# Forget gates of the first block: heads on the partitions, and the sum over tokens by a scan

## The diff under test

The weights of the gates (128 x 8) are now stationary and x moves, 256 columns: 24 products a layer into one bank, heads on the partitions. ScalarE's Abs adds the bias itself, reading the bank. VectorE adds the bias and takes the minimum with 0 in one instruction, behind Abs. The products for the sums over tokens are gone; `tensor_tensor_scan` along the row of 256 tokens on 8 partitions adds the minimum and subtracts the logarithm, and a negated copy is made from its result; both stand in VectorE's list behind the low part of the weights of the second `gate_a`. The bias is loaded as 8 x 2.

```diff
-    k.lf, k.lf2 = k.sb(m, "log_forget", [P, NB, HEADS]), k.sb(m, "log_forget_t", [P, NB, HEADS])
+    k.lf, k.lf2 = k.sb(m, "forget_min", [HEADS, S]), k.sb(m, "forget_soft", [HEADS, S])
     k.cT, k.ncT = k.sb(m, "cum_forget", [HEADS, S]), k.sb(m, "neg_cum_forget", [HEADS, S])
-    k.wf, k.bf = k.sb(m, "w_forget", [P, L1 * KT * HEADS]), k.sb(m, "b_forget", [P, L1 * HEADS])
+    k.wf, k.bf = k.sb(m, "w_forget", [P, L1 * KT * HEADS]), k.sb(m, "b_forget", [HEADS, L1])
...
 def pe_forget(k, pe, l):
-    for b in range(NB):
-        out = empty(k, pe, 2 + b, ("f_bias", l, b))
-        pe.wait_ge(*k.s.at("wf_lo"))
-        for j in range(KT):
-            i = mm3(pe, out[:, 0:HEADS], k.x[:, j, b * P:(b + 1) * P],
-                    k.wf_x[:, (l * KT + j) * HEADS:(l * KT + j + 1) * HEADS], j == 0, j == KT - 1)
-        i.then_inc(*k.s.up("f_logit", l, b))
-
-
-def pe_forget_sum(k, pe, l):
-    out = empty(k, pe, 3, ("cum", l))[0:HEADS]
-    pe.wait_ge(*k.s.at("log_f", l))
-    mm(pe, out[:, 0:128], k.lf[:, 0, :], k.con("upto"), True, True)
-    mm(pe, out[:, 128:256], k.lf[:, 0, :], k.con("ones"), False)
-    mm(pe, out[:, 128:256], k.lf[:, 1, :], k.con("upto"), False, True).then_inc(*k.s.up("cum_sum", l))
+    out = empty(k, pe, 2, ("f_soft", l, 0), ("f_min", l))[0:HEADS, 0:S]
+    pe.wait_ge(*k.s.at("wf_lo"))
+    for j in range(KT):
+        i = mm3(pe, out, k.wf_x[:, (l * KT + j) * HEADS:(l * KT + j + 1) * HEADS], k.x[:, j, :], j == 0, j == KT - 1)
+    i.then_inc(*k.s.up("f_logit", l))
 
 
 def act_forget(k, act, l):
-    x, y = k.lf[:, :, :], k.lf2[:, :, :]
+    y = k.lf2[:, :]
     act.preload_act_table_set(EXP_AND_LN)
-    act.wait_ge(*k.s.at("f_bias", l, 1))
-    act.activation(y, x, ACT.Abs).then_inc(*k.s.up("f_soft", l, 0))
+    act.wait_ge(*k.s.at("loaded_bf"))
+    act.wait_ge(*k.s.at("f_logit", l))
+    act.activation(y, k.bank[2][0:HEADS, 0:S], ACT.Abs, bias=k.bf[:, l:l + 1]).then_inc(*k.s.up("f_soft", l, 0))
     act.wait_ge(*k.s.at("f_soft", l, 0))
     act.activation(y, y, ACT.Exp, scale=-1.0).then_inc(*k.s.up("f_soft", l, 1))
     act.wait_ge(*k.s.at("f_soft", l, 1))
-    act.activation(y, y, ACT.Ln, bias=k.eps(1.0)).then_inc(*k.s.up("f_soft", l, 2))
+    act.activation(y, y, ACT.Ln, bias=k.eps(1.0)[0:HEADS]).then_inc(*k.s.up("f_soft", l, 2))
 
 
 def dve_forget(k, dve, l):
-    for b in range(NB):
-        dve.wait_ge(*k.s.at("f_logit", l, b))
-        dve.tensor_tensor(k.lf[:, b, :], k.bank[2 + b][:, 0:HEADS], k.bf[:, l * HEADS:(l + 1) * HEADS], ALU.add) \
-            .then_inc(*k.s.up("f_bias", l, b))
-
-
-def dve_forget_log(k, dve, l):
+    dve.wait_ge(*k.s.at("f_soft", l, 0))
+    dve.tensor_scalar(k.lf[:, :], k.bank[2][0:HEADS, 0:S], k.bf[:, l:l + 1], 0.0, ALU.add, ALU.min) \
+        .then_inc(*k.s.up("f_min", l))
+
+
+def dve_forget_sum(k, dve, l):
+
+    dve.wait_ge(*k.s.at("f_min", l))
     dve.wait_ge(*k.s.at("f_soft", l, 2))
-    dve.scalar_tensor_tensor(out=k.lf[:, :, :], in0=k.lf[:, :, :], scalar=0.0, in1=k.lf2[:, :, :], op0=ALU.min,
-                             op1=ALU.subtract).then_inc(*k.s.up("log_f", l))
-
-
-def dve_forget_sum(k, dve, l):
-    dve.wait_ge(*k.s.at("cum_sum", l))
-    dve.tensor_copy(k.cT[:, :], k.bank[3][0:HEADS, 0:S]).then_inc(*k.s.up("pos_cum", l))
-    dve.tensor_scalar(k.ncT[:, :], k.bank[3][0:HEADS, 0:S], -1.0, None, ALU.mult).then_inc(*k.s.up("cum", l))
+    dve.tensor_tensor_scan(k.cT[:, :], k.lf[:, :], k.lf2[:, :], 0.0, ALU.add, ALU.subtract).then_inc(*k.s.up("pos_cum", l))
+    dve.wait_ge(*k.s.at("pos_cum", l))
+    dve.tensor_scalar(k.ncT[:, :], k.cT[:, :], -1.0, None, ALU.mult).then_inc(*k.s.up("cum", l))
     dve.wait_ge(*k.s.at("cum", l))
...
     for what, n in TWO:
...
         else:
             pe_gate(k, pe, l, 2, n, what == "gate_b")
-    pe_forget_sum(k, pe, l)
     pe_merge(k, pe, l, 2)
...
         elif what == "gate_a":
             lo(k, dve)
-            if n == 0:
-                dve_forget_log(k, dve, l)
-    dve_forget_sum(k, dve, l)
+            if n == 1:
+                dve_forget_sum(k, dve, l)
     dve_merge(k, dve, l, 2)
...
-    act.dma_start(k.bf[:, :], k.aps["b_forget_rows"]).then_inc(*k.s.landed("loaded_bf"))
+    act.dma_start(k.bf[:, :], k.aps["b_forget"]).then_inc(*k.s.landed("loaded_bf"))
```

More of the change, by code:

```diff
@@ L24 @@
 TOGETHER = {
-    "vector_forget": ("f_bias", "log_f", "pos_cum", "cum"),
+    "vector_forget": ("f_min", "pos_cum", "cum"),
     "vector_rwkv_in": ("shifted", "mixed", "low_a", "head_std_max", "head_numbers", "kk", "k_scale", "k_made", "b_made",
@@ L83, in matmul @@
         return self
-    transpose = activation = tensor_tensor = tensor_scalar = scalar_tensor_tensor = matmul
+    tensor_tensor_scan = transpose = activation = tensor_tensor = tensor_scalar = scalar_tensor_tensor = matmul
     tensor_copy = tensor_reduce = reciprocal = memset = dma_start = drain = wait_ge = then_inc = matmul
@@ L3442, in small_inputs @@
         "w_forget": np.ascontiguousarray(wf.reshape(P, -1)),
-        "b_forget_rows": np.ascontiguousarray(np.broadcast_to(inputs["b_forget"].reshape(1, -1), (P, L1 * HEADS))),
+        "b_forget": np.ascontiguousarray(inputs["b_forget"].T),
         "sgu_w_spatial": np.ascontiguousarray(inputs["sgu_w_sp_2"][0].transpose(2, 0, 1)),
```

## The program it belongs to

```python
proj = _rmsnorm(h, mix_pre_g[l]) @ w_in[l]      # f_logit: 8 of its columns
log_f = jax.nn.log_sigmoid((f_logit + b_forget[l]).astype(jnp.float32)).transpose(0, 2, 1)
# in _forgetting_attention:
c = lax.cumsum(log_f.astype(jnp.float32), axis=2)
...
z = jnp.einsum('bhqd,bhkd->bhqk', qb, k).astype(jnp.float32) * scale
z = z + cb[..., :, None] - c[..., None, :]
```

## Where the time went without the edit

| | before |
|---|---|
| median of 3 runs | 3310.6 us (3306.49 to 3313.3) |
| the profiled execution's own time | 3313.89 us |
| its span | 3312.1 us |
| mean granted TensorE clock | 0.944 |
| TensorE (PE) busy | 3056.4 us, 92% of the span |
| VectorE (DVE) busy | 1768.4 us, 53% |
| ScalarE (ACT) busy | 1438.5 us, 43% |
| chain that ended last, by engine | PE 80%, DVE 9%, ACT 6%, issue 2% |

### Its profile

One profiled execution on the slowest core, in us unless ns is written; L12 is line 12 of the kernel. 1 busy time (PEld: TensorE's weight loads), 2 busy tenths in 40 slices (PEclk: granted clock), 3 DMA queues, 4 the chain that ended last, 5 costly groups with the idle time before them and its releaser, 6 DMA issues.

```text
span 3312.1 us, 53914 instructions
## 1 busy us (share of the span) xinstructions
PE 3056.4 (92%) x23632; PEld 2817.4 (85%) x23632; DVE 1768.4 (53%) x2119; ACT 1438.5 (43%) x1822; POOL 177.9 (5%) x220
## 2 busy tenths in 40 slices
PE   6999899999999899999999999989799999685798
PEld 6998898999989889989898999978798988473787
DVE  4554555455555555455556555466755553435655
ACT  4454654444454554444454444444314442321344
POOL 0000100000000100010000000000200000703000
PEclk9999999999999999999999999989799997676899
DMA  5553344555543345555544555543103543110353
GB/s 210 189 185 109 127 140 166 186 183 179 190 153 141 115 141 178 190 208 187 204 170 160 180 189 178 188 144 140 40 5 132 187 178 128 63 39 13 115 178 140
DMA packets 69090, 492.73 MB, mean 149 GB/s; under 512 B 7933, under 2 KB 9373, under 8 KB 9846
## 3 DMA queue, kind: packets, MB, share of 16 engines
q1 hardware_dynamic: 63936, 464.74, 39.3%
q10 hardware_dynamic: 4922, 24.55, 2.0%
HBM read 488.17 MB, written 1.06 MB: 148 GB/s over the span
## 4 chain that ended last, share of the span: by engine, by line
PE 80%; DVE 9%; ACT 6%; issue 2%; POOL 1%; DMA 1%; PEld 0%; PEldq 0%; ACTq 0%; DVEq 0%; SPq 0%; POOLq 0%
PE bank L104 51%; PE acc L104 28%; DVE weights_lo L318 2%; ACT weights_hi L117 2%; DVE tmp L670 1%; DVE h L663 1%; POOL hgrn_pairs_q L3103 1%; DVE h L678 1%; PEld acc L104 0%; PE acc L992 0%; ACT b_x_hi L117 0%; ACT b_att_w_by_query L982 0%; ACT L1060 0%; DVE b_x_lo L502 0%; DMA weight_ring<-in_weights 0%
## 5 line engine op out<-in xcount | busy, mean ns | idle before, releaser
L318 DVE TENSOR_TENSOR weights_lo<-weight_ring,weights_hi 128x2048 fp32r<-128x2048 f32 x440 | 1009.6, 2295 | 993.8 <-ACT weights_hi L117 993.4
L104 PE MATMUL bank<-b_x_hi,weights_hi 128*128 128x256 f32 x3624 | 1025.3, 283 | 17.2 <-DVE b_x_lo L730 8.9
L104 PE MATMUL bank<-b_x_lo,weights_hi 128*128 128x256 f32 x3624 | 1020.3, 282 | 0.0
L104 PE MATMUL bank<-b_x_hi,weights_lo 128*128 128x256 f32 x3624 | 1019.5, 281 | 0.0
L117 ACT ACTIVATE weights_hi<-weight_ring 128x2048 fp32r<-128x2048 f32 x440 | 839.7, 1908 | 404.5 <-PE acc L104 372.2
L104 PEld LDWEIGHTS bank<-b_x_hi,weights_hi 128*128 128x128 f32 x3624 | 685.4, 189 | 32.4 <-issue 18.8
L104 PEld LDWEIGHTS bank<-b_x_lo,weights_hi 128*128 128x128 f32 x3624 | 684.8, 189 | 3.4
L104 PEld LDWEIGHTS bank<-b_x_hi,weights_lo 128*128 128x128 f32 x3624 | 685.3, 189 | 0.0
L104 PE MATMUL acc<-weights_hi,b_hidden_lo 128*128 128x512 f32 x832 | 328.2, 395 | 0.0
L104 PE MATMUL acc<-weights_hi,b_hidden_hi 128*128 128x512 f32 x832 | 328.1, 394 | 0.0
L104 PE MATMUL acc<-weights_lo,b_hidden_hi 128*128 128x512 f32 x832 | 328.0, 394 | 0.0
(11 more groups left out here) (479 smaller groups left out, 4243.5 us busy)
## 6 DMA issues: line engine op xcount, KB each, us to landing
weight_ring<-in_weights SPq DMA_DIRECT2D x440, 1024.0 KB, 4.8
xn<-in_norm_rows ACTq DMA_DIRECT2D x15, 1024.0 KB, 4.8
sgu_bias_row<-in_sgu_rows ACTq DMA_DIRECT2D x1, 2048.0 KB, 9.2
sgu_norm_rows<-in_sgu_rows ACTq DMA_DIRECT2D x1, 2048.0 KB, 10.1
bias_hankel<-bias_scratch ACTq DMA_DIRECT2D x1, 1536.0 KB, 7.5
cons<-in_shape_constants SPq DMA_DIRECT2D x1, 1216.0 KB, 5.7
h<-in_x SPq DMA_DIRECT2D x1, 1024.0 KB, 7.8
mem_norm<-in_memory ACTq DMA_DIRECT2D x1, 1024.0 KB, 9.0
```

Source lines behind the costliest of these rows:

```text
L104: return pe.matmul(out, a, b, start=start, stop=stop, skip_group_check=True)
L318: dve.tensor_tensor(k.w.lo[:, n % 2, :], k.ring[:, n % RING, :], k.w.hi[:, n % 2, :], ALU.subtract) \
```

## On the chip

Run time stayed within half a per cent, down by 0.15%.

| | before | after |
|---|---|---|
| median time | 3310.91 us (22 runs) | 3305.75 us (22 runs) |
| ratio to the kernel before, 95% interval | 1 | 0.9985 (0.9978 to 0.9992) |
| the profiled execution's own time, its span | 3313.89, 3312.1 us | 3304.68, 3302.9 us |
| mean granted TensorE clock | 0.944 | 0.946 |

The change makes the kernel 0.15% faster, 5 us, with an interval of 2.6 to 7.3 us. The time lies inside the predicted range, near its upper edge; the gain is about half of the one forecast.

A forecast was written before the change was run, and what follows sets the result against it. TensorE was taken to bound the first layer block around the forget gates, VectorE and ScalarE close behind. Savings of 4.9 and 0.5 us, 5.4 a layer, 10.8 in two, less 1, turn 3310.6 into 3301.0 us, range 3296.0 to 3306.0.

The forecast's parts named there:

- The clock: Layer 0 forget products, 8 columns each, drop TensorE's granted clock from 1.00 to 0.50; the first gate unit pays 2.3 us.
- Half the products: 24 products of 256 columns take 2.95 us at full clock; first gate unit ends near 275.2 instead of 280.8, 5.6 us saved.
- The wait that comes back: ScalarE's table loads, Abs, Exp and Ln delay the sigmoid; TensorE goes on near 276.9 instead of 281.81, 4.9 us less.
- The allowance of 1 us for a clock that dips in the longer pauses: Taken off the 10.8 us saved in two layers, for TensorE's clock falling while it waits longer.
- The end of the stage: Prefix products and two copies no longer precede `branch_out_lo`; its start moves from 313.06 to near 312.5, another 0.5 us.
- The scan: Scan and negation fall into VectorE's idle time beside the second gate unit.
- The forecast's way to slower: Element-by-element scan at 0.04 us each takes 10 us, delays second pair's scores some 8 us a layer: 3316; slower 0.04.
- the sum: Whole kernel: 5.4 us in each of two layers, 10.8 us, less 1 us; 3310.6 becomes 3301.0.

## Looking back

### Why half of the forecast gain arrived

The change gains about 10 us where it acts, in the memory attention of each of the two layers from its first scores to its merge (the two stages below), and loses a part of that because its new tiles moved other tiles in SBUF. By the comparison taken that part measures 2 to 7 us; 5 us, half of the gain, lies between. With the changed kernel's instructions and all other tiles at their old bytes, the time was 0.9965 of the kernel before (0.9952 to 0.9979), 11.6 us less; with the new bytes it was 0.9985 (0.9978 to 0.9992), 5 us less. The intervals of the two just overlap, so the size of that loss is less certain than its cause, which the traces show: in the changed kernel the products of the v and output projections start every 120.0 ns where they started every 113.5, and the kernel before, with its tiles moved to the same bytes, shows 120.0 too. Roughly 960 products of the first block have x stationary, and 960 times 6.5 ns is an estimate of 6 us. Of the whole first block without the two stages the traces show less: with the old bytes it took 1305.0 to 1309.0 us in three traces, with the new bytes 1308.7 to 1311.7 in five, 3 us more on average.

- **The clock.** The forecast took from the trace that 48 products moving 8 columns each bring TensorE's granted clock from 1.00 to 0.50, and that the gate unit behind them (48 products, the first of a layer) pays 2.3 us for it. The traces bear it out: with the old products merely widened to 256 moving columns the clock stayed at 1.00, the gate unit took 5.66 us instead of 8.23, and the kernel was 7.2 us faster (ratio 0.9976, 0.9966 to 0.9986). This is the largest single part of the gain.
- **Half the products.** 24 wide products were priced at 2.95 us with the clock held, and the first gate unit was to end 5.6 us earlier. In the trace after, the 24 start within 2.93 us, 263.08 to 266.01; the scores and they take 4.75 us together instead of 7.90, and the last product of the first gate unit ends at 271.80, 10.4 us behind the first scores, where it was 16.1: 5.8 us.
- **The wait that comes back.** The forecast let TensorE go on to the second gate unit 4.9 us earlier, held by ScalarE's two table loads and three functions (Abs, Exp, Ln). It went on 12.42 us behind the first scores instead of 17.13: 4.7 us. With those functions and VectorE's minimum moved behind the next gate unit the pause fell from 2.05 to 1.0 us, and the kernel took 0.9969 of the kernel before (0.9960 to 0.9979) where the changed kernel in the same set took 0.9988 (0.9976 to 1.0000), with the tiles at the same bytes. The pause is the second thing to win back, beside the places. The allowance of 1 us for a clock that dips in the longer pauses has its rows too: of the ten second gate units in five traces (two layers each) that have the pause of 2 us, four took 7.3 to 7.4 us instead of 5.9; of ten with the pause of 1 us, none did. Four in ten times 1.5 us and two layers is an estimate of 1.2 us.
- **The end of the stage.** 0.5 us a layer was forecast for the prefix products and copies that no longer stand ahead of the branch's low parts. From the last values' product to the merge it was 2.60 us before and 2.15 after in layer 0, and 2.40 and 2.15 in layer 1: 0.45 and 0.25 us, right in layer 0 and half in layer 1.
- **The scan.** The forecast's way to slower was a scan at 0.04 us an element, 10 us in all, a price that no row showed. It took 0.67 us for 256 elements, 2.6 ns each, in VectorE's idle time. The Trainium skill ("DVE: opcode table, instruction layouts, handler registers and perf-mode slots", section 6, "Datapath and trigger behaviour") says that this scan runs at half throughput because each element's result goes back to an earlier stage. The trace agrees in direction: the negation of the same 256 elements took 0.28 us.
- **The step that failed is the sum.** The forecast added what the two stages save, 10.8 us, took off 1 us for the clock and had the rest, 9.8 us, for the kernel's gain (3310.6 less that is 3300.8, which it gave as 3301.0). The stages do save 10.4 us in the trace, and the kernel gained 5.2. It held everything outside them fixed, and tile places are outside them: the two new tiles are 1,024 bytes a partition where the old were 64, and x and all behind it moved by 1,888 bytes. A size in the list of allocations was part of the change, and was not priced. That the measured 3305.75 us still lies within the forecast's 3296.0 to 3306.0, by 0.25 us, is luck as far as this term goes: the range was not drawn for it.

What stays open is how the place sets the interval, and by how much exactly it took from the gain: the kernel before at the new places measured 1.0007 (0.9996 to 1.0018), not clear of no loss, though its first block took 5 us longer in the trace (1408.6 against 1403.3). One trace doesn't isolate the places, because the granted clock stood at 0.50 for 20 to 31 us of the first block outside the two stages, more in some executions than in others. Moving the tiles by 32 bytes made the kernel before 18 us slower (1.0058, 1.0042 to 1.0075) and the changed kernel 17 to 18 us faster (0.9933 against 0.9985 to 0.9988 of the kernel before), so the place within 64 bytes may play a part; but with x at 177600 and at 179520, both multiples of 64, the products of layer 1's q and k projections, with x moving, start every 117.8 and every 113.5 ns. Which tile matters, x alone or also the hidden activations behind it, was not separated.

### What to carry to other kernels

Count the moving columns of small products, not only the products: what the run of narrow ones cost here against the same run widened was 0.55 us of its own and 2.6 us in the clock of the work behind it. Swapping which side is stationary kept the clock and halved the products. And when a change adds, grows or drops a tile, every tile behind it moves; before the change is judged, time it once with the other tiles held at their old bytes, because here 32 bytes of padding were worth more (17 to 19 us) than the whole change (5 us). In a tuned kernel the padding ahead of the most-read tiles is a parameter to sweep by itself.

### What the runs showed of the hardware

- At a granted clock of 1.00, with nothing waited for, products of one shape (128 x 128 stationary, 256 columns moving, fp32r) started at distances from 113.4 to 120.0 ns. The same instructions with their tiles moved had other distances: 113.5 ns became 120.0 in the v projection, 117.8 became 119.9 in the q and k projections. The durations in the profile's groups hardly show it (the largest group of products has 283 ns in the kernel before and 284 in the changed one).
- The Trainium skill ("TensorE: Matmul & The Clock Gate", section "Wait — 56ns, not 53.3ns?") gives the distance of neighbouring products at full clock as the columns divided by 2.4 GHz plus about 2.5 ns. By that an estimate for 256 columns is 109.2 ns. None of the stretches here is that fast: the widened gate products, whose moving side reads the same 8 columns 32 times, come nearest with 111.7 ns, and the others lie 4 to 11 ns above it.
- 48 products moving 8 columns each started every 0.11 us, as the widened ones with 256 columns did (111.7 ns at full clock in both): at this size the narrow side bought no time at all.
